# The pooled branch's inputs computed transposed together with the meta rows, the trailing means by shifted sums, the gate bias as a 17th row

### Which function is being tuned?

```python
u = rmsnorm(h, norm1_w)                      # h: 16 meta rows, then 256 tokens, 2048 wide
q, k, v, r, glr, pu = split(u @ w_in)        # 512, 512, 1024, 1024, 16, 1024 columns
logg = log_sigmoid(glr @ gate_w2 + gate_b) / 16
o_gla = rmsnorm(gla_chunked(q * 128**-0.5, k, v, logg), gla_norm_w) * silu(r)
# multiscale pool: group g of 256 columns, window w = (2, 4, 8, 16)[g]
y = window_sum(pu, w) / count - pu
o_pool = (y @ pool_w[g]) * pool_scale
h = h + concat([o_gla, o_pool]) @ w_out
```

### What was edited?

The value columns take the narrow stages, the gate latents ride with the first of them, which now comes first, and the latents get a column of ones, so that the bias is row 17 of the same product. The pooled columns become a stage of four chunks of 256 columns in which the weights are stationary and the 272 rows (meta and tokens, `lhi` and `llo`) move, so that the result is transposed. It is scaled by a row of inverse norms (`rsB`, made by `turn_rs`), the trailing means are built by VectorE from shifted sums, and the band products and tables are gone. The two halves of the queries lie in one tile (`q4`), and a head's scores take one product per token tile in place of two.

```diff
-        Stage("k2", "w_in_2", 1, deep, 2, CH), Stage("pu0", "w_in_2", 1, deep, 2, PUC[0]),
-        Stage("pu1", "w_in_2", 1, deep, 2, PUC[1]), Stage("q2", "w_in_2", 1, deep, 2, CH),
-        Stage("pu2", "w_in_2", 1, deep, 2, PUC[2]), Stage("v2", "w_in_2", 2, deep, 2, CH), Stage("r2", "w_in_2", 2, deep, 2, CH),
+        Stage("v0", "w_in_2", 1, deep, 2, GRANK + VC[0]), Stage("k2", "w_in_2", 1, deep, 2, CH), Stage("q2", "w_in_2", 1, deep, 2, CH),
+        Stage("v1", "w_in_2", 1, deep, 2, VC[1]), Stage("v2", "w_in_2", 1, deep, 2, VC[2]),
+        Stage("pu", "w_in_2", 4, 4, 4, PGC), Stage("r2", "w_in_2", 2, deep, 2, CH),
...
+        q4 = sb("q4", [P, GLA_H, TT, 4, CHUNK], F32, r0 + 22 * KB)
         oneM = sb("oneM", [P, CH], F32, r0 + 30 * KB)
-        metaT = sb("metaT", [P, KT, P], F32R, r4)
+        metaT = sb("metaT", [P, KT, 3 * META], F32R, r4)
+        lhi = sb("lhi", [P, KT, LEN], F32R, r1)
+        llo = sb("llo", [P, KT, LEN], F32R, r1 + KT * LEN * 4)
+        x4hi, x4lo = lhi[:, :, META:], llo[:, :, META:]
...
+        yhi, ylo = ahi[:, 8:, :], alo[:, 8:, :]
+        put = [sb(f"put{g}", [P, 2, LEN], F32, p_at + g * 2 * LEN * 4 if g < 3 else r4 + 4608) for g in range(4)]
+        run = [sb(f"run{i}", [P, 2, LEN], F32, r4 + i * 2 * LEN * 4) for i in range(2)]
...
+                if s.name == "v0":
+                    latents, values = unit_source(s, j, uu)
+                    sp.dma_start(dst[:, :, 0:GRANK], latents).then_inc(raw_full[u % RING], 16)
+                    sp.dma_start(dst[:, :, GRANK:], values).then_inc(raw_full[u % RING], 16)
+                    return
...
+            def turn_rs():
+                pe.wait_ge(sem("rs_diag"), 1)
+                n = b[0]
+                b[0] += 1
+                pe.wait_ge(tp_done, n - 1)
+                ones = const_of("ones")
+                pe.matmul(tp[n % 2][:, 0:META], ones[0:META, :], diagM[0:META, :], start=True, stop=True)
+                for t in range(TT):
+                    mm = pe.matmul(tp[n % 2][:, META + t * P:META + (t + 1) * P], ones, diag[:, t, :], start=True, stop=True)
+                mm.then_inc(tp_full, 1)
             pe.wait_ge(tp_done, BATCH["meta", 0][0] + 1)
-            product(S["k2"], 0, bhi, blo, need="x4", hooks=turns("x4", LAST), meta=True)
-            product(S["pu0"], 0, bhi, blo, meta=True, before=lambda: pe.wait_ge(sem("norm1_rs"), 1))
-            other = xb[(S["pu1"].c0 + 1) % 2]
+            product(S["v0"], 0, x4hi, x4lo, need="x4", hooks=join(turns("x4", LAST), {7: [turn_rs]}), meta=True)
...
-                    pe.matmul(o[0:n, :], glrT[0:GRANK, t * P:t * P + n], gw2[0:GRANK, :], start=True, stop=False)
-                    pe.matmul(o[0:n, :], const_of("ones")[0:1, 0:n], brow[0:1, :], start=False, stop=True).then_inc(sem("graw"), 1)
-            product(S["pu1"], 0, bhi, blo, hooks={2: [turn_latents], 4: [gate_logits]}, meta=True)
+                    pe.matmul(o[0:n, :], glrT[0:GRANK + 1, t * P:t * P + n], gw2[0:GRANK + 1, :], start=True, stop=True).then_inc(sem("graw"), 1)
+            product(S["k2"], 0, x4hi, x4lo, meta=True, before=lambda: pe.wait_ge(sem("norm1_rs"), 1),
+                    hooks={1: [turn_latents], 2: [gate_logits]})
...
+            product(S["q2"], 0, x4hi, x4lo, hooks={0: [sums_from_start], 3: [sums_to_end], 4: [sums_over_chunk]})
...
+            product(S["v1"], 0, x4hi, x4lo, hooks={0: [lambda: turn_keys(0)], 1: [lambda: turn_keys(1)], 3: [lambda: turn_decayed_queries(0)],
+                                                   4: [lambda: turn_decayed_queries(1)]}, meta=True, before=banks_out)
+            product(S["v2"], 0, x4hi, x4lo, meta=True)
...
-                    k_ = kTc[:, h, t * P:(t + 1) * P]
-                    pe.matmul(tp[0][:, t * P:t * P + 64], k_, qA[:, h, t, 0:64], start=True, stop=True)
-                    mm = pe.matmul(tp[0][:, t * P + 64:t * P + P], k_, qB[:, h, t, 64:P], start=True, stop=True)
+                    mm = pe.matmul(tp[0][:, t * P:(t + 1) * P], kTc[:, h, t * P:(t + 1) * P], q4[:, h, t, 0:4:3, :], start=True, stop=True)
...
-            product(S["r2"], 0, bhi, blo, hooks={0: [lambda: head_in(0)], 2: [lambda: head_out(0), lambda: head_in(1)],
-                                                 4: [lambda: head_out(1), lambda: head_in(2)], 6: [lambda: head_out(2), lambda: head_in(3)]})
-            def pooled(f):
-                n = b[0]
-                b[0] += 1
-                if f == 0:
-                    pe.wait_ge(sem("gla_o"), GLA_H)
-                if f >= 2:
-                    pe.wait_ge(tp_done, n - 1)
-                band, bm = const_of("band"), const_of("band_meta")
-                for i in range(2):
-                    ct = 2 * f + i
-                    g, cs = ct // 2, slice(NCH // 2 * CH + ct * P, NCH // 2 * CH + (ct + 1) * P)
-                    o = tp[n % 2][:, i * SEQ:(i + 1) * SEQ]
-                    pe.matmul(o, nat[:, 0, cs], band[:, g * SEQ:(g + 1) * SEQ], start=True, stop=False)
-                    pe.matmul(o[:, P:SEQ], nat[:, 1, cs], band[:, g * SEQ:g * SEQ + P], start=False, stop=False)
-                    mm = pe.matmul(o[:, 0:P], puM[0:META, ct * P:(ct + 1) * P], bm[0:META, g * P:(g + 1) * P], start=False, stop=True)
-                mm.then_inc(tp_full, 1)
-            product(S["r2"], 1, bhi, blo, hooks=join({0: [lambda: head_out(3)]}, {2 + f: [lambda f=f: pooled(f)] for f in range(4)},
-                                                     turns("mixed", {6: [0], 7: [1]})))
-            pe.wait_ge(tp_done, BATCH["pool", 3][0] + 1)
+            def pooled_inputs(j, hooks):
+                s = S["pu"]
+                c = s.c0 + j
+                pe.wait_ge(evac_act, c - 1)
+                pe.wait_ge(evac_dve, c - 1)
+                for uu in range(s.units):
+                    for hook in hooks.get(uu, []):
+                        hook()
+                    u = s.u0 + j * s.units + uu
+                    slot, first, last = u % RING, uu == 0, uu == s.units - 1
+                    pe.wait_ge(lo_done, u + 1)
+                    for k in range(s.kt):
+                        kt = uu * s.kt + k
+                        for i in range(2):
+                            o, wc = acc[c % 2][i][:, 0:LEN], slice(k * PGC + i * P, k * PGC + (i + 1) * P)
+                            pe.matmul(o, whi[:, slot, wc], lhi[:, kt, :], start=first and k == 0, stop=False)
+                            pe.matmul(o, whi[:, slot, wc], llo[:, kt, :], start=False, stop=False)
+                            mm = pe.matmul(o, wlo[:, slot, wc], lhi[:, kt, :], start=False, stop=last and k == s.kt - 1)
+                    mm.then_inc(unit_used, 1)
+            pooled_inputs(0, {1: [lambda: head_in(0)], 3: [lambda: head_out(0), lambda: head_in(1)]})
+            pooled_inputs(1, {1: [lambda: head_out(1), lambda: head_in(2)], 3: [lambda: head_out(2), lambda: head_in(3)]})
+            pooled_inputs(2, {1: [lambda: head_out(3)]})
+            pooled_inputs(3, {})
+            product(S["r2"], 0, x4hi, x4lo)
+            def heads_out():
+                pe.wait_ge(sem("gla_o"), GLA_H)
+            product(S["r2"], 1, x4hi, x4lo, hooks=join({6: [heads_out]}, turns("mixed", {6: [0], 7: [1]})))
+            pe.wait_ge(sem("pooled_lo"), 4)
...
+            s = S["pu"]
+            for j, hooks in enumerate(({3: [lambda: head_out(0)]}, {1: [lambda: head_out(1)], 3: [lambda: head_out(2)]},
+                                       {1: [lambda: head_out(3)], 2: [heads_root]}, {})):
+                along(s, j, hooks)
+                ended(s, j)
+                act.activation(put[j][:, 0, :], acc[(s.c0 + j) % 2][0][:, 0:LEN], ACT.Copy).then_inc(evac_act, 1)
+            def hi_pooled(g):
+                act.wait_ge(sem("pooled_y"), g + 1)
+                act.activation(yhi[:, 2 * g:2 * g + 2, :], run[YAT[g]][:, :, META:], ACT.Copy).then_inc(sem("pooled_hi"), 1)
             s = S["r2"]
             for j in range(2):
                 p = (s.c0 + j) % 2
-                along(s, j, join({0: [lambda: head_out(3)], 1: [heads_root]}, {2 + f: [lambda f=f: hi_batch("pool", f, yhi)] for f in range(4)}, his_mixed({6: [0], 7: [1]}))
-                      if j else {2 * h + 2: [lambda h=h: head_out(h)] for h in range(3)})
+                along(s, j, join({0: [lambda: hi_pooled(3)]}, his_mixed({6: [0], 7: [1]})) if j else
+                      {2 * g + 1: [lambda g=g: hi_pooled(g)] for g in range(3)})
...
+                for t in range(TT):
+                    scaled(diag[:, t, :], ident, "norm1", t)
+                dve.tensor_scalar(diagM[0:META, :], ident[0:META, 0:META], rsM, None, ALU.mult).then_inc(sem("rs_diag"), 1)
+            def rs_out():
+                n = BATCH["rsb", 0][0]
+                dve.wait_ge(tp_full, n + 1)
+                dve.tensor_copy(rsB[:, :], tp[n % 2][:, 0:LEN]).then_inc(tp_done, 1)
+            s = S["v0"]
```

(141 more changed lines are left out.)

49 lines of the change are left out of this document (20 added, 29 removed).

### What does the profiler show before the change?

The page is one execution under the profiler, slowest core; times in us unless marked ns, Lnnn a source line. Parts: engine busy times, 40 slices in busy tenths (PEclk is TensorE's granted clock), DMA queues, the critical chain, the costliest instruction groups (busy, mean ns, idle before and its releaser), DMA issues.

```text
span 2172.2 us, 25430 instructions
## 1 busy us (share of the span) xinstructions
PE 2139.6 (99%) x10132; PEld 1787.0 (82%) x10132; DVE 1182.6 (54%) x1291; ACT 1056.1 (49%) x1381; POOL 112.9 (5%) x100
## 2 busy tenths in 40 slices
PE   7999999999999999999999999999999999999997
PEld 6888888888898888888887878888888888888886
DVE  5555565556666555556544445555555555555554
ACT  5343666545564555455634325454444444444443
POOL 0000334000000221000000000000000000000000
PEclk9999999999999999999999999999999999999999
DMA  7666554555555544555543534556666566666653
GB/s 257 185 187 185 157 158 143 185 184 192 176 177 167 151 144 139 192 180 181 179 131 108 157 102 140 181 179 187 190 194 192 183 193 189 185 191 190 189 187 131
DMA packets 198532, 375.74 MB, mean 173 GB/s; under 512 B 11795, under 2 KB 27893, under 8 KB 197894
## 3 DMA queue, kind: packets, MB, share of 16 engines
q1 hardware_dynamic: 198422, 374.21, 55.2%
HBM read 372.07 MB, written 2.10 MB: 172 GB/s over the span
## 4 chain that ended last, share of the span: by engine, by line
PE 95%; ACT 2%; DVE 1%; POOL 1%; issue 1%; DMA 0%; SPq 0%; DVEq 0%; ACTq 0%; POOLq 0%
PE acc L453 28%; PE acc L455 28%; PE acc L454 28%; PE tp L469 3%; PE xb L459 1%; PE xb L458 1%; ACT whi L884 1%; PE tp L563 1%; PE xb L669 0%; PE xb L670 0%; DVE wlo L1333 0%; POOL roped L1857 0%; POOL turn L1857 0%; PE xb L554 0%; PE acc L678 0%
## 5 line engine op out<-in xcount | busy, mean ns | idle before, releaser
L1333 DVE TENSOR_TENSOR wlo<-raw,whi 128x1024 fp32r<-128x1024 f32 (+4 forms) x714 | 867.1, 1217 | 839.9 <-ACT whi L884 838.6
L884 ACT ACTIVATE whi<-raw 128x1024 fp32r<-128x1024 f32 (+4 forms) x714 | 738.6, 1036 | 875.1 <-PE acc L455 788.9
L453 PE MATMUL acc<-whi,ahi 128*128 128x512 f32 x1568 | 621.9, 397 | 0.1
L455 PE MATMUL acc<-whi,alo 128*128 128x512 f32 x1568 | 612.2, 390 | 0.0
L454 PE MATMUL acc<-wlo,ahi 128*128 128x512 f32 x1568 | 611.2, 390 | 0.0
L453 PE MATMUL acc<-whi,bhi 128*128 128x512 f32 (+3 forms) x1120 | 432.3, 386 | 0.5 <-ACT stg L1023 0.5
L455 PE MATMUL acc<-whi,blo 128*128 128x512 f32 (+3 forms) x1120 | 425.3, 380 | 0.0
L454 PE MATMUL acc<-wlo,bhi 128*128 128x512 f32 (+3 forms) x1120 | 425.2, 380 | 0.0
L455 PEld LDWEIGHTS acc<-whi,alo 128*128 128x128 f32 x1568 | 294.6, 188 | 62.7
L454 PEld LDWEIGHTS acc<-wlo,ahi 128*128 128x128 f32 x1568 | 295.2, 188 | 58.4
L453 PEld LDWEIGHTS acc<-whi,ahi 128*128 128x128 f32 x1568 | 295.0, 188 | 58.3 <-issue 0.5
(11 more groups left out here) (280 smaller groups left out, 1405.5 us busy)
## 6 DMA issues: line engine op xcount, KB each, us to landing
raw<-in_mlp_w SPq DMA_DIRECT2D x256, 512.0 KB, 4.2
raw<-in_w_in_a SPq DMA_DIRECT2D x128, 512.0 KB, 3.8
raw<-in_w_ple_gate SPq DMA_DIRECT2D x64, 512.0 KB, 3.7
raw<-in_w_in SPq DMA_DIRECT2D x48, 512.0 KB, 3.6
raw<-in_w_in_b SPq DMA_DIRECT2D x40, 512.0 KB, 3.6
raw<-in_w_out_a SPq DMA_DIRECT2D x32, 512.0 KB, 3.9
raw<-in_w_out_b SPq DMA_DIRECT2D x32, 512.0 KB, 4.1
raw<-in_w_out SPq DMA_DIRECT2D x32, 512.0 KB, 4.4
```

The costliest lines, as they stand in the source:

```text
L453: pe.matmul(o, hi[:, kt, tok], whi[:, slot, wc], start=start, stop=False)
L455: mm = pe.matmul(o, lo[:, kt, tok], whi[:, slot, wc], start=False, stop=stop)
L884: act.activation(whi[:, u % RING, 0:n], raw[:, u % RING, 0:n], ACT.Copy).then_inc(hi_done, 1)
L1333: dve.tensor_tensor(wlo[:, u % RING, 0:n], raw[:, u % RING, 0:n], whi[:, u % RING, 0:n].bitcast(F32), ALU.subtract).then_inc(lo_done, 1)
```

### What were the times without the change?

| | |
|---|---|
| median of three runs | 2174.2 us (2174.0 to 2176.8) |
| the profiled execution | 2174.19 us, span 2172.2 us |
| TensorE busy | 2139.6 us, 99% |
| VectorE, ScalarE busy | 1182.6 us (54%), 1056.1 us (49%) |
| chain that ended last | PE 95%, ACT 2%, DVE 1%, POOL 1%, issue 1% |

### Did it help?

Change in run time: -1.6%.

The changed kernel takes 2140.76 us, median of four runs (2139.83 to 2141.11), where the kernel before took 2175.38 us beside it: a ratio of 0.9841, 95% interval 0.9829 to 0.9854, or 34.6 us less. That is 1.6% faster, the way that was forecast, and inside the range.

What follows compares the result with a forecast made beforehand. TensorE, busy 99% of the span, was taken to bound the kernel. Terms -9 -9.7 -5 -5.2 -2 -1.5 +2 gave about -30 us, so 2143 us, range 2134 to 2153.

Steps and rivals of the forecast that it cites:

- two 512-column stages: Last layer's value stages, about 58 us, replaced by 384 transposed products of 272 columns at about 0.128 us, 49 us: 9 us saved.
- four band batches: Batches that leave TensorE; one held it 2.4 us, from 1319.94 to 1322.36, so 9.7 us saved.
- gate logits with the bias: The three bias products go; one took 1.9 us, put at 5 us together.
- waits: First head's 3.1 us wait for the meta tokens' value rows and the 2.1 us wait for log gates go: 5.2 us.
- clock outside the logits: TensorE's lowered clock between the long stages; with fewer small products and waits, 2 us counted back.
- score products: Fewer score products on TensorE give some 1.5 us.
- turning the row scales: Added work: turning under 1 us and perhaps 1 us of waiting for the scales, 2 us in the sum.
- The rival: r2 stage: dependent VectorE steps hold up weight splits, starving TensorE over 35 us, about 2180 us; slower given 0.03.

### Why was the prediction right?

The main cause of the 34.6 us: TensorE, which is busy 99% of the time in both kernels, got a shorter stream of products in the input part of the third layer (about 25 us), and the reordering took away its two waits there (5.2 us) and most of a lowered clock (4.1 us), while nothing new made it wait. The forecast was this mechanism with 30 us in sum, 2143 us (2134 to 2153); 2140.76 us was measured. Read from the two traces, in starts of TensorE's products:

| part | before, us | after, us | gain, us | forecast, us |
|---|---|---|---|---|
| two 512-column stages, replaced by the transposed pooled products | 58.06 | 48.4 | 9.6 | 9 |
| four band batches (the trailing means as products) | 4 x 2.42 | 0 | 9.7 | 9.7 |
| gate logits with the bias | 7.92 | 2.87 | 5.0 | 5 |
| waits (first head 3.1, log gates 2.1) | 5.2 | 0 | 5.2 | 5.2 |
| clock outside the logits | 5.8 lost | 1.7 lost | 4.1 | 2 |
| score products: a head's products, four heads | 4 x 5.20 | 4 x 4.80 | 1.6 | 1.5 |
| turning the row scales | 0 | 0.8 | -0.8 | -2 |

The clock lost is a stretch's length times one minus its granted clock (2.6 us behind the logits before, 1.7 us after), and for the first head what its block took over the later ones (3.2 us). The parts give 34.4 us; the stretch that holds them, from the layer's first input product to the first pool product, became 33.9 us shorter (274.57 to 240.65). Where the half microsecond between them lies is open.

**The pooled products, forecast at 0.128 us each from the pace of 256 columns.** They took 0.126 us. With the meta rows left out, and so the moving side cut from 272 to 256 columns, the kernel took 2137.4 us in place of 2140.8 and the stage 64.59 us in place of 67.75, so the columns set the pace and not the weight loads. With only the orientation put back (eight passes per k-tile, rows stationary) the kernel took 2151.95 us, 11.2 us more, and the stage 79.66 us. The gain comes from the meta rows: as stationary columns they need two passes of their own, each of which costs as much as a full one (15.1 us for 128 passes); as moving columns they add 16 to 256 (3.2 us). The Trainium skill, "TensorE: Matmul & The Clock Gate", under "Back-to-back issue gap", gives the isolated gap of one matmul at the full clock as N/2.4 ns and 2.5 ns on top; an estimate by it is 109 ns for 256 columns and 116 ns for 272. The traces are about 10 ns above both (0.118 to 0.120 and 0.126 us), and the measured numbers decide; the step between the two widths agrees, 0.007 us against the 0.008 us measured.

**The band batches and the bias, forecast as worth the time that they held TensorE.** With the bands of the kernel before replaced by transposes alone the kernel took 2168.1 us in place of 2175.7, and 8.3 us went in its trace; with the bias alone made a 17th row it took 2170.05 us, 5.7 us less. Nothing hid these products: the next product of the stream starts behind them. The Trainium skill, "TensorE: Matmul & The Clock Gate", Part 2, says that matmuls stay in program order and only weight loads are pulled ahead; the trace agrees, as a band batch set between two units moved the next unit by its whole 2.42 us. Of the 5.0 us of the logits only 2.6 us are the three bias products at the full clock (0.86 us each); the rest is clock, which was 0.68 in the logits before and is 1.00 now. That second part is not sure by itself: in the trace with the bias alone changed, where the waits stayed, the same clock was lost again behind them, and the stretch became only 2.7 us shorter. In the changed kernel, which has neither wait, the clock outside the logits cost 1.7 us in all.

**The waits, forecast to go with none in their place.** They did: the 3.1 us ahead of the first head, which now starts one unit into the pooled stage, and the 2.1 us for the log gates (the log-sigmoid of the gate logits) are in the trace no more. The rival was that VectorE, with the shifted sums in the r2 stage (the last input columns of the layer), would hold up the splitting of the weights and starve TensorE by over 35 us. These lines from VectorE's timeline in the changed kernel show the third group's sums, in time order:

```profile
1283.92 0.43 DVE L1836 TENSOR_TENSOR put<-put,rsB 128x272 f32<-128x272 f32 x1
1284.38 0.72 DVE L1842 TENSOR_TENSOR run<-put 128x542 f32<-128x542 f32 x1
1285.14 1.47 DVE L1842 TENSOR_TENSOR run<-run 128x538 f32<-128x538 f32 x2
1286.64 0.69 DVE L1844 SCALAR_TENSOR_TENSOR run<-run,put 128x512 f32<-128x512 f32 x1
1287.25 1.22 DVE L1372 TENSOR_TENSOR wlo<-raw,whi 128x1024 fp32r<-128x1024 f32 x1
1288.98 1.23 DVE L1372 TENSOR_TENSOR wlo<-raw,whi 128x1024 fp32r<-128x1024 f32 x1 [0.51 <-ACT whi L914]
```

A weight split follows at once, and another after half a microsecond's pause. VectorE is nearly full there, 27.02 us busy in the 30.77 us from 1269.23, and TensorE, whose weights are split three units ahead, is busy for all of them. About 12 us of sums were added where the stream did not need VectorE.

**The clock, forecast at 2 us.** This was the term that was mis-sized: it gave 4.1 us outside the logits, and some 2.4 us inside them. Of the 4.1 us, 3.2 us lay in the block of the first head, behind its wait. From the head's first product to its first output product this took 11.41 us, where the later heads took 8.19 us. The table by stretch of the kernel before (the granted clock is the third column from the end) has the first head's products and the stream behind them, and then the stream behind the second head:

```profile
1268.13:1271.59 3.46, 3.46 (x16) 2.12 (x17) 1.20 (x2) 0.00 (x0) 0.72 (x1) 0.75 0.41 121
1271.59:1279.54 7.95, 7.95 (x26) 6.37 (x26) 3.09 (x5) 1.06 (x1) 0.00 (x0) 0.68 0.04 15
1284.74:1290.31 5.57, 5.57 (x25) 4.61 (x25) 3.09 (x5) 1.06 (x1) 0.00 (x0) 1.00 0.04 17
```

With the first head put back to the start of its stage in the changed kernel, the stage took 73.35 us in place of 67.75: a wait of 2.46 us came back, and with it 6.06 us at a granted clock of 0.50. The forecast counted that wait by its own length; it cost about twice as much. What was added, on the other hand, was forecast at 2 us and cost 0.8 us, since TensorE did not wait for the row scales. The two misses (2.1 and 1.2 us) push the same way: the parts give 34.4 us where the terms of the forecast give 30.4, and the time came out 2 us under 2143.

Not tried alone: the merged score products and the log gates' wait, which stand on the traces only. The clock's share is that of the two traces; other executions of the kernel before took up to 2177 us.

### What carries over to other kernels?

When a few rows ride beside full token tiles, count what they cost as the stationary side (a whole pass each) and as the moving side (their columns alone), and turn the product round where the consumer can take the transposed result. On an engine that is busy 99% of the time, price a removed product by the distance between the starts around it, and check that the engine taking over the work has room in that very stage. Price a wait of TensorE together with the clock of the stretch behind it, and as a range: behind the wait of 2.1 us for the log gates the granted clock was 1.00 in the next 5 us, and with the bias alone changed, behind 2.3 us at the same place, it was 0.66.

### What was not expected?

At the gate logits the clock falls in both kernels, with TensorE idle at no time: inside them before, behind them after the change. The table by stretch of the kernel before, in its logits and behind them, and then of the changed one, likewise (the granted clock is the third column from the end; a value between 0.50 and 1.00 is a mean over parts of the stretch at 1.2 and at 2.4 GHz):

```profile
1133.96:1141.88 7.92, 7.92 (x13) 1.84 (x12) 0.87 (x1) 1.97 (x3) 0.00 (x0) 0.68 0.44 135
1141.88:1148.00 6.12, 6.12 (x25) 6.12 (x25) 0.00 (x0) 1.65 (x2) 0.00 (x0) 0.58 0.00 0
```

```profile
1104.29:1107.16 2.87, 2.87 (x8) 0.77 (x7) 1.22 (x1) 2.24 (x3) 0.00 (x0) 1.00 0.40 151
1107.16:1114.00 6.84, 6.84 (x24) 4.98 (x24) 0.12 (x1) 1.78 (x3) 0.00 (x0) 0.75 0.28 79
```

Ahead of the fall stood products of 17 rows (16 rows and 1 row before), and no wait. In the changed kernel 2.87 us of them ran at the full clock, and the 512-column products behind them then lost 1.7 us (a quarter of 6.84 us); before, 7.92 us of them ran at 0.68 and the products behind lost 2.6 us at 0.58. In the run with the first head put back, the fall stood behind a wait of 2.46 us and the head's small products. Which of these, the few rows or the wait, brings the clock down was not tried apart, and a wait of 2.1 us before had no fall behind it.
